# Norm weights multiplied into the weight matrices, and one set of transposed tiles for keys, values and the FFN behind them

**Profiler page.** The page is one execution under the profiler, slowest core; times in us unless marked ns, Lnnn a source line. Parts: engine busy times, 40 slices in busy tenths (PEclk is TensorE's granted clock), DMA queues, the critical chain, the costliest instruction groups (busy, mean ns, idle before and its releaser), DMA issues.

```text
span 1650.7 us, 19832 instructions
## 1 busy us (share of the span) xinstructions
PE 1596.9 (97%) x7758; PEld 1314.5 (80%) x7758; DVE 965.9 (59%) x1247; ACT 777.0 (47%) x1021; POOL 76.9 (5%) x127
## 2 busy tenths in 40 slices
PE   7999979999999899999989999999999889999998
PEld 5888868888888788887868888888887667888887
DVE  6554567656563765536666563755447876665543
ACT  5444444455452544536545452644446435454431
POOL 2000011000000100001000000000002210000000
PEclk9999989999999899999999999999999989999999
DMA  7654546556564555544346564565455332655541
GB/s 253 210 187 169 185 156 215 203 168 206 177 204 147 166 174 183 198 160 147 121 140 206 185 197 158 175 201 191 166 184 147 116 114 83 226 178 190 179 169 74
DMA packets 129996, 285.16 MB, mean 173 GB/s; under 512 B 15522, under 2 KB 30112, under 8 KB 129904
## 3 DMA queue, kind: packets, MB, share of 16 engines
q1 hardware_dynamic: 126784, 275.37, 49.7%
q0 software_dynamic: 2640, 7.59, 1.7%
q10 hardware_dynamic: 480, 0.93, 0.2%
HBM read 282.78 MB, written 1.06 MB: 172 GB/s over the span
## 4 chain that ended last, share of the span: by engine, by line
PE 82%; issue 11%; DVE 4%; ACT 1%; DMA 1%; POOL 1%; SPq 0%; DVEq 0%; POOLq 0%; ACTq 0%
PE ps L956 25%; PE ps L958 25%; PE ps L957 25%; PE ps L946 4%; DVE w_lo L1467 1%; PE ps L1173 1%; DMA g_v<-in_gmlp_w_s 1%; PE ps L1026 0%; PE ps L1143 0%; PE ps L1139 0%; DMA w_raw<-in_ffn_w_up 0%; PE ps L1126 0%; POOL stat L2012 0%; DVE stat L1742 0%; PE ps L1136 0%
## 5 line engine op out<-in xcount | busy, mean ns | idle before, releaser
L1467 DVE TENSOR_TENSOR w_lo<-w_raw,w_hi 128x1024 fp32r<-128x1024 f32 (+2 forms) x525 | 630.4, 1217 | 428.3 <-ACT w_hi L1240 423.4
L1240 ACT ACTIVATE w_hi<-w_raw 128x1024 fp32r<-128x1024 f32 (+2 forms) x525 | 546.6, 1053 | 480.5 <-PE ps L958 454.0
L956 PE MATMUL ps<-w_hi,nT_hi 128*128 128x512 f32 (+2 forms) x1504 | 581.8, 387 | 19.3 <-DVE w_lo L1467 11.4
L958 PE MATMUL ps<-w_hi,nT_lo 128*128 128x512 f32 (+2 forms) x1504 | 569.1, 378 | 0.0
L957 PE MATMUL ps<-w_lo,nT_hi 128*128 128x512 f32 (+2 forms) x1504 | 568.1, 378 | 0.0
L956 PEld LDWEIGHTS ps<-w_hi,nT_hi 128*128 128x128 f32 x1504 | 287.1, 191 | 74.6 <-DVE w_lo L1467 15.9
L958 PEld LDWEIGHTS ps<-w_hi,nT_lo 128*128 128x128 f32 x1504 | 286.9, 191 | 53.0
L957 PEld LDWEIGHTS ps<-w_lo,nT_hi 128*128 128x128 f32 x1504 | 287.4, 191 | 47.7
L956 PE MATMUL ps<-w_hi,f_hT_hi 128*128 128x512 f32 x528 | 209.3, 396 | 0.0
L958 PE MATMUL ps<-w_hi,f_hT_lo 128*128 128x512 f32 x528 | 208.4, 395 | 0.0
L957 PE MATMUL ps<-w_lo,f_hT_hi 128*128 128x512 f32 x528 | 208.2, 394 | 0.0
(11 more groups left out here) (289 smaller groups left out, 1028.0 us busy)
## 6 DMA issues: line engine op xcount, KB each, us to landing
w_raw<-in_ffn_w_gate SPq DMA_DIRECT2D x264, 256.0 KB, 3.0
w_raw<-in_ffn_w_up SPq DMA_DIRECT2D x264, 256.0 KB, 3.5
w_raw<-in_ffn_w_down SPq DMA_DIRECT2D x132, 512.0 KB, 3.9
w_raw<-in_w_in SPq DMA_DIRECT2D x36, 512.0 KB, 3.6
w_raw<-in_gmlp_w_in SPq DMA_DIRECT2D x32, 512.0 KB, 4.9
w_raw<-in_gmlp_w_out SPq DMA_DIRECT2D x16, 512.0 KB, 4.5
w_raw<-in_mla_w_o SPq DMA_DIRECT2D x8, 512.0 KB, 4.1
w_raw<-in_w_out SPq DMA_DIRECT2D x8, 512.0 KB, 4.6
```

Source lines behind the costliest of these rows:

```text
L956: e.matmul(dst, x[0], w[0], start=start, stop=False, skip_group_check=True)
L958: return e.matmul(dst, x[1], w[0], start=False, stop=stop, skip_group_check=True)
L1240: e.activation(w_hi[:, j % SPLIT, 0:a * w], w_raw[:, j % RAW, 0:a * w], ACT.Copy).then_inc(hi_made.sem, hi_made.mark(j))
L1467: e.tensor_tensor(w_lo[:, j % SPLIT, 0:a * w], w_raw[:, j % RAW, 0:a * w], hi.bitcast(F32), ALU.subtract).then_inc(lo_made.sem, lo_made.ma ...
```

**Starting point.**

- median of three runs: 1651.86 us (1651.04 to 1653.71)
- profiled execution: 1652.49 us, span 1650.7 us, mean granted TensorE clock 0.987
- TensorE products busy: 1596.9 us, 97% of the span
- VectorE busy: 965.9 us, 59%
- ScalarE busy: 777.0 us, 47%
- ScalarE copy of a weight block, 128x1024: mean 1053 ns, 525 of all shapes
- VectorE subtraction of a weight block, 128x1024: mean 1217 ns, 525 of all shapes
- VectorE weighting into `gained`: 29.7 us in 44
- TensorE waiting for the low half of transposed tiles: 6.7 us in 5 waits, of which 3.5 us in 3 between 555.2 and 574.7 us
- TensorE waiting for low halves of weights: 12.0 us in 8 waits

**Task.**

```python
def rms_norm(x, g):
    return x * lax.rsqrt(jnp.mean(x * x, axis=-1, keepdims=True) + RMS_EPS) * g

def swiglu(n, w_gate, w_up, w_down):          # 1024 -> 2816 -> 1024
    return (jax.nn.silu(n @ w_gate) * (n @ w_up)) @ w_down

for layer in range(2):
    f = swiglu(rms_norm(h, ffn_pre_g[layer, 0]), w_gate, w_up, w_down)
    h = h + 0.5 * rms_norm(f, ffn_post_g[layer, 0])
    n = rms_norm(h, mix_pre_g[layer])
    m = gmlp_mixer(n, ...) if layer == 0 else mla_mixer(n, k_nope, k_rope, v, ...)
    h = h + rms_norm(m, mix_post_g[layer])
    f = swiglu(rms_norm(h, ffn_pre_g[layer, 1]), ...)
    h = h + 0.5 * rms_norm(f, ffn_post_g[layer, 1])
    if layer == 0:                             # the projection "kv": 1024 -> 320
        ckv = rms_norm(h, kv_norm_g) @ w_dkv
        c = rms_norm(ckv[..., :256], kv_a_norm_g)
        k_nope, v = split(c @ w_ukv)
# then the third layer: FFN, two attentions on split(rms_norm(h, mix_norm) @ w_in), FFN
```

**Modification.** The tiles of `h` are no longer weighted. Instead the norm weight, one value per partition, is the scale of ScalarE's copy of a weight block and the factor of a fused multiply-subtract on VectorE; a block that holds several row groups is done in as many instructions. This holds for all projections that read a normed input, 353 of the 525 blocks. The high and low halves of transposed tiles are made straight from PSUM. `kv` and FFN 2 read one set of transposed tiles, and their units run in one list: `kv` of block 0, six units of FFN 2's first slice of block 0, `kv` of block 1, the last two units of block 0, then block 1. The planner's modelled times follow the new steps.

```diff
-    "nT": [("PE", 0.44), ("DVE", 0.69), ("ACT", 0.63), ("DVE", 0.69)], ...
+    "nT": [("PE", 0.44), ("ACT", 0.55), ("DVE", 0.64)], ...
-SPLIT_US = {"ACT": 1.05, "DVE": 1.24}
+SPLIT_US = {"ACT": 1.14, "DVE": 1.24}
...
-        def ffn_groups(f, planned, post, stage_next):
+        def ffn_groups(f, planned, post, stage_next, before=None):
...
+                if s == 0 and before:
+                    first = range(len(before.units))
+                    plan.run([(before, 0, i) for i in first] + [(g, 0, i) for i in range(6)] + [(before, 1, i) for i in first]
+                             + [(g, 0, 6), (g, 0, 7)] + [(g, 1, i) for i in range(8)])
+                else:
+                    plan.group(g)
...
         def kv_items(b):
-            return [("kv_out", b), ("nT", "f2", b, 0), ("nT", "f2", b, 1), ("kv_square", b), ("kv_norm", b), ("cT", b)]
+            return [("kv_out", b), ("kv_square", b), ("kv_norm", b), ("cT", b)]
...
-        plan.group(g)
-        ffn_groups(2, f_w[2], d["ffn_post_g"][1, 0], "mla")
+        ffn_groups(2, f_w[2], d["ffn_post_g"][1, 0], "mla", g)
...  ScalarE, high half of a weight block
+                for k in range(a):
+                    at, row = slice(k * w, (k + 1) * w), plan.gain[j] + k
+                    ins = e.activation(w_hi[:, j % SPLIT, at], w_raw[:, j % RAW, at], ACT.Copy, scale=gcol[:, row:row + 1])
+                ins.then_inc(hi_made.sem, hi_made.mark(j))
...  VectorE, low half of a weight block
+                for k in range(a):
+                    at, row = slice(k * w, (k + 1) * w), plan.gain[j] + k
+                    ins = e.scalar_tensor_tensor(out=w_lo[:, j % SPLIT, at], in0=w_raw[:, j % RAW, at], scalar=gcol[:, row:row + 1],
+                                                 in1=hi[:, at].bitcast(F32), op0=ALU.mult, op1=ALU.subtract)
+                ins.then_inc(lo_made.sem, lo_made.mark(j))
...  the tiles of h
-            def weighted(event, n, row):
...
-                e.tensor_tensor(g, src, gain, ALU.mult).then_inc(tbank.sem(event), 1)
...
+            def nT_part(stage, b, q):
+                lo_of(("nT", stage, b, q), nT, 4 * q, 4, b, tbank)
```

More of the change, by code:

```diff
@@ L118 @@
     "bias_rows": [("PE", 0.5), ("DVE", 0.4), ("POOL", 0.1)],
-    "nT": [("PE", 0.44), ("DVE", 0.69), ("ACT", 0.63), ("DVE", 0.69)], "measure": [("ACT", 1.2), ("DVE", 0.1), ("POOL", 2.2)],
+    "nT": [("PE", 0.44), ("ACT", 0.55), ("DVE", 0.64)], "measure": [("ACT", 1.2), ("DVE", 0.1), ("POOL", 2.2)],
     "post": [("ACT", 1.55), ("DVE", 0.2), ("POOL", 0.8, "side"), ("DVE", 1.5)], "h_add": [("DVE", 1.5)],
@@ L126 @@
     "kv_out": [("ACT", 0.55)], "kv_square": [("ACT", 0.6), ("DVE", 0.1), ("POOL", 0.8)], "kv_norm": [("DVE", 2.4)],
-    "cT": [("PE", 0.33), ("ACT", 0.3), ("DVE", 0.4), ("ACT", 0.4), ("DVE", 0.4)], "kT": [("PE", 1.44), ("ACT", 0.6)],
+    "cT": [("PE", 0.33), ("ACT", 0.3), ("ACT", 0.4), ("DVE", 0.4)], "kT": [("PE", 1.44), ("ACT", 0.6)],
     "v": [("PE", 1.36), ("DVE", 0.69)], "ql_out": [("ACT", 1.6), ("DVE", 0.2), ("POOL", 0.8)], "ql_norm": [("DVE", 0.5)],
-    "qlT": [("PE", 0.44), ("DVE", 0.69), ("ACT", 0.63), ("DVE", 0.69)], "qr": [("PE", 1.44), ("DVE", 1.9)],
+    "qlT": [("PE", 0.44), ("ACT", 0.55), ("DVE", 0.64)], "qr": [("PE", 1.44), ("DVE", 1.9)],
     "qn": [("PE", 2.9), ("ACT", 0.6)], "qr_turn": [("PE", 0.22), ("ACT", 0.4)],
@@ L142 @@
 }
-TURNS = {"gain_cols": 1, "bias_rows": 1, "nT": 1, "hT": 2, "ws_turn": 1, "yT": 2, "cT": 2, "qlT": 1, "qr_turn": 1, "att2": -1,
+TURNS = {"gain_cols": 1, "bias_rows": 1, "nT": 2, "hT": 2, "ws_turn": 1, "yT": 2, "cT": 3, "qlT": 2, "qr_turn": 1, "att2": -1,
          "dk": 2, "ikT": 1, "cumT": 1, "head_turn": 1, "mT": 2}
-STAGED = {"nT": 1, "qlT": 1, "cT": 2}
 HOP = 0.12
-SPLIT_US = {"ACT": 1.05, "DVE": 1.24}
+SPLIT_US = {"ACT": 1.14, "DVE": 1.24}
 LOAD_US, LOAD_LATENCY = 2.45, 2.0
@@ L199, in __init__ @@
         self.clock, self.done = dict.fromkeys(("PE", "ACT", "DVE", "POOL", "DMA"), 0.0), {}
-        self.units, self.n_hi, self.n_split, self.n_begun, self.n_used, self.over = [], 0, 0, 0, 0, set()
+        self.units, self.gain, self.n_hi, self.n_split, self.n_begun, self.n_used, self.over = [], [], 0, 0, 0, 0, set()
         self.load_done, self.hi_done, self.split_done, self.use_done = {}, {}, {}, {}
@@ L203, in __init__, with weights, beside @@
         self.n_turns, self.turn_free, self.turn_of = 0, [0.0, 0.0], {}
[L204 to L210, removed]
+    def weights(self, w, ranges, gain=None):
+        return self.beside([(w, a, b) for a, b in ranges], gain)
+    def beside(self, columns, gain=None):
         width = sum(b - a for _, a, b in columns)
@@ L219, in beside @@
             self.units.append([(wv[:, k0:k1, a:b], b - a) for wv, a, b in views])
+            self.gain.append(None if gain is None else gain + k0)
             out.append((len(self.units) - 1, list(range(k0, k1))))
@@ L266, in emit_part @@
                 self.turn_free[place] = 1e9
-        if STAGED.get(cue[0]) == n:
-            k = len(self.stage_of) % 2
-            self.stage_of[cue], self.stage_former[cue], self.staged[k] = k, self.staged[k], cue
         self.steps[-1].parts.append((engine, cue, [p[0] for p in parts[:n]].count(engine)))
@@ L293, in may_go @@
             return False
[L294 to L297, removed]
         if engine == "PE":
@@ L417, in group, with run @@
                 order.append((1, i - lag))
-        for b, i in order:
+        self.run([(g, b, i) for b, i in order])
+    def run(self, order):
+        for g, b, i in order:
+            n = len(g.units)
             if g.units[i] == min(g.last_unit(p[4]) for p in g.pieces[-1] + g.pieces[0]):
@@ L498, in build @@
         post_g = sb("post_g", [P, D])
-        gained = sb("gained", [P, 2, BANK])
+        second_g = sb("second_g", [P, 2, BANK])
         cst = sb("cst", [P, 6 * P])
@@ L538, in build @@
         us = [work[:, :, 0:BANK], work[:, :, BANK:D]]
-        ln_gb = [gained, post_g[:, :].rearrange("p (n c) -> p n c", n=2)]
+        ln_gb = [second_g, post_g[:, :].rearrange("p (n c) -> p n c", n=2)]
         ffn_memory(1)
@@ L585, in build @@
         small = work[:, :, BANK:D]
-        bias1, bias2 = post_g[:, :], gained[:, :, :].rearrange("p a c -> p (a c)")
+        bias1, bias2 = post_g[:, :], second_g[:, :, :].rearrange("p a c -> p (a c)")
         gates = (gate_a, gate_b)
@@ L621, in build @@
         lo_made, chain = signal("w_lo"), signal("dve_chain")
-        n_lo_made = signal("dve_nT_lo")
         means, h_added, dve_out = signal("dve_means"), signal("dve_h_added"), signal("dve_out")
@@ L626, in build @@
                       bias_out, bias_in, hg_in, *out_done, unit_used, turned_out, product, hi_made, tanh_made, hi_out,
-                      squares, act_out, exped, lo_made, chain, n_lo_made, means, h_added,
+                      squares, act_out, exped, lo_made, chain, means, h_added,
                       dve_out, roots, zeroed, ln_made]
@@ L635, in arrival @@
             def arrival(b, kt):
-                return ("nT", stage, b, kt // 4), n_lo_made.sem, n_lo_made.after(("nT", stage, b, kt // 4))
+                event = ("nT", stage, b, kt // 4)
+                return event, tbank.sem(event), tbank.emptied(event)
             return arrival
@@ L652, in add_chain @@
             return items
-        row_after = {"f0": R["ffn_pre_g"], "gmlp": R["mix_pre_g"], "f1": R["ffn_pre_g"] + 8, "kv": R["kv_norm_g"],
-                     "f2": R["ffn_pre_g"] + 16, "mla": R["mix_pre_g"] + 8, "f3": R["ffn_pre_g"] + 24,
-                     "f4": R["ffn1_norm_2"], "mix": R["mix_norm_2"], "f5": R["ffn2_norm_2"]}
+        ffn_gain = [R["ffn_pre_g"] + 8 * f for f in range(4)] + [R["ffn1_norm_2"], R["ffn2_norm_2"]]
         feeds = {"gmlp": "f0", "f1": "gmlp_out", "kv": "f1", "mla": "f2", "f3": "mla_out", "f4": "f3", "mix": "f4", "f5": "x_out"}
@@ L663, in ffn_plan @@
                 n = min(BANK, F - c0)
-                slices.append((n, plan.beside([(wg, c0, c0 + n), (wu, c0, c0 + n)])))
+                slices.append((n, plan.beside([(wg, c0, c0 + n), (wu, c0, c0 + n)], ffn_gain[f])))
             return slices, plan.weights(wd, [(0, D)])
-        def ffn_groups(f, planned, post, stage_next):
+        def ffn_groups(f, planned, post, stage_next, before=None):
             slices, down = planned
@@ L671, in items @@
                     return [("silu", f, s, b), ("hT", f, s, b)]
-                g = Group(("silu", f, s), nT, n_arrival(f"f{f}"), items, None if s == 0 and f else 5)
+                g = Group(("silu", f, s), nT, n_arrival("kv" if before else f"f{f}"), items, None if s == 0 and f else 5)
                 g.n = n
@@ L684, in build @@
         f_w = [ffn_plan(0, d["ffn_w_gate"][0, 0], d["ffn_w_up"][0, 0], d["ffn_w_down"][0, 0])]
-        w_gmlp = [plan.weights(d["gmlp_w_in"][0], [(c, c + D)]) for c in (2048, 3072, 0, 1024)]
+        w_gmlp = [plan.weights(d["gmlp_w_in"][0], [(c, c + D)], R["mix_pre_g"]) for c in (2048, 3072, 0, 1024)]
```

(67 more changed lines are left out.)

**Outcome.** The edit saved 0.81% of the run time.

The changed kernel takes 1638.72 us (median of four runs, 1638.05 to 1639.97) against 1651.99 us of the kernel before beside it. The ratio is 0.9919, 95% interval 0.9902 to 0.9937: 13.3 us faster. The profiled executions, whose spans are 1650.7 and 1636.2 us, differ by 14.5 us.

A forecast was written before the change was run, and what follows sets the result against it. TensorE was taken to bound the kernel, busy 97% of the span. From 1651.9 us, minus 12.5 (key/value stretch), minus 2 (other stages), plus 1 (longer splits), it predicted about 1638.5 us, range 1631 to 1645.

The forecast's parts named there:

- The key/value stretch: Short key/value projection between two FFNs: TensorE's 19.5 us shrink to 7.9 us; with two groups behind it, 12.5 us saved.
- The other stages: Outside the key/value stretch: chain loses one 0.69 us VectorE pass, 3.2 us of low-tile waits lie there; 2 us saved.
- The cost: Fused multiply-subtracts add about 25 us of VectorE, balanced by 44 dropped weightings; hidden save perhaps 1 us, start and attention.
- The feared case: Where attention fills VectorE, late scaled copies and fused subtractions stall TensorE, clock falls: about 1660 us; slower given 0.03.

**Why the prediction was right.**

The forecast was 1638.5 us and the kernel took 1638.7 us, but only one of its three terms had the right size; the two others were both too small and nearly cancelled, which is luck.

- **The key/value stretch, forecast at 12.5 us saved, measured 12.66 us.** This is the main cause of the result. Before, TensorE was busy for 13.3 of 19.5 us there, at a clock of 0.74; now it never waits in the stretch and runs at the full clock. The term came from counting what TensorE has to do there (48 products and two transposition groups, 7.9 us), calling the rest recoverable, and adding 0.9 us for two groups behind the stretch that go too, and that held.
- **Which part of the change does it.** The forecast credited the shared tiles together with the mixed order, six FFN units of token block 0 between the two halves of `kv`. With the shared tiles and the order unmixed the kernel took 1647.1 us; with neither it took 1647.0 us. So sharing by itself moved nothing that the times can tell, and the mixing brought about 8 us (1647.1 against 1638.7 us). The traces of the stretch say the same: it took 146.6 us before, 143.0 with the weights alone, 142.0 with the tiles shared as well, and 133.9 with the mixing. The weights' part, 3.5 us, comes with a chain one VectorE pass shorter. Without mixing, 3.5 us of products on block 0 did not cover block 1's adding, transposing and rounding, and a new wait of 3.5 us for block 0's keys came in where sharing had freed time. How much mixing would win without sharing is open: FFN 2's tiles of block 0 would then have to be transposed and rounded a second time before its units could stand there, and no such kernel was run.
- **The other stages, forecast at 2 us saved, measured 6.0 us** (1.56 + 3.26 + 1.19). This step was mis-sized, and it counted the wrong waits: of the 3.2 us that TensorE waited for low halves of tiles outside the stretch, 1.5 us stayed, and 0.9 of what went lay at the start and is not part of the 6.0 us. From MLA to FFN 3 TensorE lost two other waits too, 1.5 us for ScalarE to copy a pair of key blocks out of PSUM and 0.6 us for a low half of weights. For the gains ahead of `kv` and in the third layer no single cause is shown. All three gains are the weights' own: with the weights alone the same stages were shorter than before by 1.56, 2.63 and 1.75 us, 5.9 us together (each figure from one trace).
- **The cost, forecast at 1 us for the longer splits, measured 4.15 us lost at the start, and not by the splits.** With every block split by the plain forms, which leaves the norm weights out, and in the same order, the kernel took 1638.5 us, although VectorE and ScalarE together worked 65 us less. The order had changed. Given the new steps and modelled durations, the planner put four low halves of weights ahead of the first rotary angles where it had put five, and TensorE waited 7.8 us instead of 3.2 us for low halves between 11 and 35 us. Of these, 5.0 us lie at the angles, where it had been 2.0; that is about 3 of the 4.15 us, and for the rest, ahead of the angles, no run isolates the cause. With the small VectorE operations for the angles begun at the planner's 40 us instead of 16, the kernel took 1632.4 us, and FFN 0's first half ended 5.1 us earlier than in the changed kernel. The angles' place cost the kernel before something too (the 2.0 us, and a clock of 0.93 from 11 to 35 us), so not all of these 5.1 us are the change's doing; the traces with one and the same start order also differ there by up to 2.7 us.
- **The feared case**, late splits that stall TensorE where attention fills VectorE, did not come: from FFN 3's first down product to FFN 5's the kernel is 1.2 us shorter than before. Its price was also added up wrongly: ten stalls of 2 us with as much lost to the clock are 40 us, which would have made about 1680 us and not 1660.

A scaled copy of 128x1024 on ScalarE takes 1148 ns on average, against 1057 ns for the plain copy of that shape before, 91 ns more. The Trainium skill, "ScalarE: Activation LUTs", section "What ACT_TABLE_LOAD costs", gives each per-partition pointer operand as about 93 ns more than an immediate, and the trace agrees.

**What to carry to other kernels.**

When the busiest engine waits in a short stage between long ones, count its bare work there; the rest is the most that can be won. Here independent work of the neighbouring stage, put between the halves of the short one, won about 8 of 12.7 us. Taking work out of the chain may only hand the freed time to the next item in an engine's queue. Work moved onto engines with slack can be free, 65 us here, but new steps and modelled durations can reorder whatever a planner places, so compare the two traces from their first microseconds on.

**What the runs showed of the hardware that was not expected.**

The fused multiply-subtract costs VectorE little more than the plain subtraction on large blocks: 1281 against 1223 ns for 128x1024 in SBUF, 58 ns for the whole instruction, where the forecast had 66 ns for 512 columns from another pair of rows. At 512 columns the two take 747 and 687 ns, so each further column costs 1.04 ns in the one and 1.05 ns in the other. The Trainium skill, "Vector Engine (DVE) Microarchitecture Reference", section "7. Points that are easy to get wrong", says that this operation halves its throughput with two sources in SBUF that are not bf16. Against the plain two-source subtraction of the same shape the trace shows no such halving (1281 against 1223 ns), and the measurement decides.

The clock fell to its low level where no single wait was long: with the weights alone, the waits of TensorE ahead of the fall were 0.62, 1.21 and 1.23 us, with transpositions between them and seven products behind the last, and the products then went from one per 0.15 us to one per 0.27 us, at a granted clock of 0.50 until 573.6 us. Seventeen products of the projection started at that pace, each 0.12 us slower, which makes about 2 us more (an estimate from these two steps). So a handful of short waits in one place cost more than their sum of 3.1 us.
